# Half of the routed experts' gate/up as products of rounded parts and rests, with part of the down rest on GpSimd

## What was changed

Of the eight chunks of gate/up, chunks 0 to 3 become three float32r products each; chunks 4 to 7 stay plain. ScalarE rounds the first half of the gate/up weights one expert ahead and the first half of the transposed tokens, VectorE makes the rests, in place over the weights. The down rest is made half by VectorE, half by GpSimd. ScalarE writes both halves of y. GpSimd's order becomes down rest of e, scatter of e-1, gather of e+4. The last norm's vectors are loaded near the end of the loop. Buffers move for it.

```diff
-    xgT = [at(f"xgT{i}", 136 + 4 * i, DK, CAP) for i in range(2)]
-    y = [at(f"y{i}", 144 + 4 * i, D) for i in range(2)]
+    xg = [at(f"xg{i}", kb, D) for i, kb in enumerate((128, 132, 172, 176))]
+    xgT_hi = [at(f"xgT_hi{i}", 144 + 6 * i, DK, CAP, dt=F32R) for i in range(2)]
+    xgT_lo = [at(f"xgT_lo{i}", 147 + 6 * i, DK, CAP, dt=F32R) for i in range(2)]
+    xgT_rest = [at(f"xgT_rest{i}", 145.5 + 6 * i, 4, CAP) for i in range(2)]
+    over_xgT = at("over_xgT", 144, DK, CAP)
+    y = [at(f"y{i}", 164 + 4 * i, D) for i in range(2)]
     oh = [at(f"oh{i}", 182.5 + i, TB, CAP, dt=BF16) for i in range(AHEAD)]
-    h_sb = at("h_sb", 156, FE)
-    sg = at("sg", 157, FE)
-    hT = at("hT", 158, 2, CAP)
-    hT_hi = at("hT_hi", 158, 2, P, dt=F32R)
-    hT_lo = at("hT_lo", 159, 2, P, dt=F32R)
-    wd_hi = [at(f"wd_hi{i}", 96 + 8 * i, 2, D, dt=F32R) for i in range(2)]
-    wd_lo = [at(f"wd_lo{s}", 24 * s + 16, 2, D, dt=F32R) for s in range(SLOTS)]
+    h_sb = at("h_sb", 180, FE)
+    sg = at("sg", 186.5, FE)
+    hT = at("hT", 188.5, 2, CAP)
+    hT_hi = at("hT_hi", 188.5, 2, P, dt=F32R)
+    hT_lo = at("hT_lo", 189.5, 2, P, dt=F32R)
+    w_hi = [at(f"w_hi{i}", kb, 2048, dt=F32R) for i, kb in enumerate((136, 96, 156, 104))]
+    w_lo = [at(f"w_lo{s}", 24 * s, 24 * KB // 4, dt=F32R) for s in range(SLOTS)]
...
+    Wgu_lo, Wd_lo = zip(*[weights(w) for w in w_lo])
+    def half(view, j):
+        return view[:, :, 4 * j:4 * j + 4, :]
+    def gu_hi(n, j):
+        return w_hi[(3 * n + j) % 4][:, :].rearrange("p (g k f) -> p g k f", g=2, k=4)
+    def d_hi(n):
+        return w_hi[(3 * n + 1) % 4][:, :].rearrange("p (k n) -> p k n", k=2)
...
-        sp.wait_ge(v_filled, NO_V["yd", TB - 1, 1] + 1)
-        for name, dst, src in (("g2", g2, a["ln2_g"]), ("b2", b2, a["ln2_b"])):
-            sp.dma_start(dst[:, :], src[0].partition_broadcast(P)).then_inc(loaded[name], 16)
...
+        def lo_half(e, n):
+            pool.wait_ge(d_his, e + 1)
+            s = (n + 2) % SLOTS
+            pool.tensor_tensor(Wd_lo[s][:, 1, :], Wd[s][:, 1, :], d_hi(n)[:, 1, :], ALU.subtract).then_inc(d_lo_p, 1)
         def scatter_e(e, n, first=False):
-            pool.wait_ge(y_s, e + 1)
-            pool.wait_ge(y_v, e + 1)
+            pool.wait_ge(y_made, 2 * e + 2)
...
+        def expert(e, n, first=False, last=False):
+            lo_half(e, n)
+            if not first:
+                scatter_e(e - 1, n - 1, first=isinstance(e, int) and e - 1 < 2)
+            if not (isinstance(e, int) and e >= E - AHEAD):
+                gather_e(e + AHEAD, n + AHEAD)
+        run_experts(pool, expert)
+        scatter_e(E - 1, E - 1)
...
+        def gu_rounded(n, j):
+            act.activation(gu_hi(n, j), half(Wgu[(n + 2) % SLOTS], j), ACT.Copy).then_inc(gu_his, 1)
         shared_silu(0)
         shared_silu(1)
         scores_of(TB - 1)
...
         shared_silu(2)
         shared_hT(1)
         shared_silu(3)
+        act.wait_ge(gu_loaded[2], 32)
+        act.wait_ge(v_filled, NO_V["gu", TB - 1] + 1)
+        gu_rounded(0, 0)
         shared_hT(2)
         shared_hT(3)
+        act.wait_ge(x1_stored, 16 * TB)
         def finish_y(e, n, first=False):
-            act.wait_ge(down_summed, e * 2 + 1)
             if not first:
                 act.wait_ge(scattered[n % 2], y_free(e, n))
-            act.activation(y[n % 2][0:CAP, 0:512], bank[5][0:CAP, :], ACT.Copy, scale=slot_weight(n % UNROLL)).then_inc(y_s, 1)
+            for j in range(2):
+                act.wait_ge(down_summed, e * 2 + (1 + j))
+                act.activation(y[n % 2][0:CAP, j * 512:(j + 1) * 512], bank[5 + j][0:CAP, :], ACT.Copy,
+                               scale=slot_weight(n % UNROLL)).then_inc(y_made, 1)
         def transpose_x(e, n):
             act.wait_ge(xgT_summed, e * 2 + 1)
-            act.activation(xgT[n % 2][:, 0:4, :], slots4(bank[2]), ACT.Copy).then_inc(xgT_s, 1)
-        def expert(e, n, first=False, last=False):
-            act.wait_ge(d_loaded[(n + 2) % SLOTS], (e - n % SLOTS) * 4 + 16)
-            if isinstance(e, int) and e < 2:
+            act.activation(xgT_hi[n % 2][:, 0:4, :], slots4(bank[2]), ACT.Copy).then_inc(xgT_his, 1)
+        def round_gu(e, n):
+            s = (n + 2) % SLOTS
+            act.wait_ge(gu_loaded[s], (e - n % SLOTS) * 8 + 32)
+            if isinstance(e, int) and e < 3:
                 emptied_v(act, ("yd", TB - 1, 1))
             else:
-                act.wait_ge(down_summed, e * 2 - 2)
-            act.activation(wd_hi[n % 2][:, :, :], Wd[(n + 2) % SLOTS], ACT.Copy).then_inc(hi_made, 1)
+                act.wait_ge(down_summed, e * 2 - 4)
+            gu_rounded(n, 0)
+        def expert(e, n, first=False, last=False):
+            if not last:
+                round_gu(e + 1, n + 1)
             act.wait_ge(gu_summed, e + 1)
             if not first:
                 act.wait_ge(h_made, e)
             act.activation(sg[0:CAP, :], bank[0][0:CAP, 0:FE], ACT.Silu).then_inc(silu_made, 1)
             if not last:
                 transpose_x(e + 1, n + 1)
+            act.wait_ge(d_loaded[(n + 2) % SLOTS], (e - n % SLOTS) * 4 + 16)
+            act.activation(d_hi(n), Wd[(n + 2) % SLOTS], ACT.Copy).then_inc(d_his, 1)
             if not first:
                 finish_y(e - 1, n - 1, first=isinstance(e, int) and e - 1 < 2)
             act.wait_ge(hT_summed, e + 1)
...
-        for b in range(1, TB):
-            shared_add(b)
+        def gu_rest(e, n, j):
+            dve.wait_ge(gu_his, e + 1)
+            s = (n + 2) % SLOTS
+            dve.tensor_tensor(half(Wgu_lo[s], j), half(Wgu[s], j), gu_hi(n, j), ALU.subtract).then_inc(gu_los, 1)
+        gu_rest(0, 0, 0)
+        shared_add(1)
+        shared_add(2)
+        shared_add(3)
         def indices(buf, done):
             weight_of(bank[1][0:CAP, 0:COLS], buf).then_inc(done, 1)
             index_of(bank[1][0:CAP, 0:COLS], buf).then_inc(done, 1)
-        def finish_y(e, n, first=False):
-            dve.wait_ge(down_summed, e * 2 + 2)
-            if not first:
-                dve.wait_ge(scattered[n % 2], y_free(e, n))
-            dve.tensor_scalar(y[n % 2][0:CAP, 512:1024], bank[6][0:CAP, :], slot_weight(n % UNROLL), None, ALU.mult).then_inc(y_v, 1)
         def transpose_x(e, n):
+            dve.wait_ge(xgT_his, e + 1)
+            dve.tensor_tensor(xgT_lo[n % 2][:, 0:4, :], slots4(bank[2]), xgT_hi[n % 2][:, 0:4, :],
+                              ALU.subtract).then_inc(xgT_los, 1)
             dve.wait_ge(xgT_summed, e * 2 + 2)
-            dve.tensor_copy(xgT[n % 2][:, 4:8, :], slots4(bank[3])).then_inc(xgT_v, 1)
+            dve.tensor_copy(xgT_rest[n % 2][:, :, :], slots4(bank[3])).then_inc(xgT_los, 1)
         def make_slots(e, n):
             if not first and not (tail and e + AHEAD - 1 >= E):
                 make_indices(e + (AHEAD - 1), n + AHEAD - 1)
-            dve.wait_ge(hi_made, e + 1)
-            s = (n + 2) % SLOTS
-            dve.tensor_tensor(wd_lo[s][:, :, :], Wd[s], wd_hi[n % 2][:, :, :], ALU.subtract).then_inc(lo_made, 1)
+            if not last:
+                gu_rest(e + 1, n + 1, 0)
             dve.wait_ge(silu_made, e + 1)
             if not first:
                 dve.wait_ge(hT_summed, e)
                 transpose_x(e + 1, n + 1)
             if not tail:
                 make_slots(e + AHEAD, n + AHEAD)
-            if not first:
-                finish_y(e - 1, n - 1, first=isinstance(e, int) and e - 1 < 2)
+            dve.wait_ge(d_his, e + 1)
+            s = (n + 2) % SLOTS
+            dve.tensor_tensor(Wd_lo[s][:, 0, :], Wd[s][:, 0, :], d_hi(n)[:, 0, :], ALU.subtract).then_inc(d_lo_v, 1)
             dve.wait_ge(hT_hi_made, e + 1)
             dve.tensor_tensor(hT_lo[:, :, 0:CAP], slots4(bank[4])[:, 0:2, :], hT_hi[:, :, 0:CAP], ALU.subtract).then_inc(hT_lo_made, 1)
...
         def down_e(e, n, first=False):
-            pe.wait_ge(lo_made, e + 1)
+            pe.wait_ge(d_lo_v, e + 1)
+            pe.wait_ge(d_lo_p, e + 1)
             pe.wait_ge(hT_lo_made, e + 1)
             if not first:
-                pe.wait_ge(y_s, e)
-                pe.wait_ge(y_v, e)
+                pe.wait_ge(y_made, e * 2)
             s = (n + 2) % SLOTS
             for j in range(2):
                 cols = slice(j * 512, (j + 1) * 512)
                 summed(bank[5 + j][:, :], [pair for k in range(2) for pair in (
-                    (hT_hi[:, k, :], wd_hi[n % 2][:, k, cols]), (hT_hi[:, k, :], wd_lo[s][:, k, cols]),
-                    (hT_lo[:, k, :], wd_hi[n % 2][:, k, cols]))]).then_inc(down_summed, 1)
+                    (hT_hi[:, k, :], d_hi(n)[:, k, cols]), (hT_hi[:, k, :], Wd_lo[s][:, k, cols]),
+                    (hT_lo[:, k, :], d_hi(n)[:, k, cols]))]).then_inc(down_summed, 1)
+        def gate_up_half(e, n, j):
+            if j:
+                w = half(Wgu[(n + 2) % SLOTS], 1)
+                for k in range(4):
```

(72 more changed lines are left out.)

## What the kernel has to compute

```python
def swiglu(h, wg, wu, wd):
    return (jax.nn.silu(h @ wg) * (h @ wu)) @ wd
...
    def expert_block(acc, blk):
        tok, wt, e = blk
        y = swiglu(xt_pad[tok], w_gate[e], w_up[e], w_down[e]) * wt[:, None]
        return acc.at[tok].add(y), None
```

## Where the time went without the edit

| | before |
|---|---|
| median of 3 runs | 1091.46 us (1090.03 to 1092.06) |
| span of the profiled execution | 1087.7 us |
| PE busy | 1011.2 us (93%) |
| PEld busy | 574.1 us (53%) |
| DVE busy | 555.9 us (51%) |
| ACT busy | 361.9 us (33%) |
| POOL busy | 317.3 us (29%) |
| chain that ended last: share of PE | 83% |
| POOL, earlier subtraction 128x1024 to float32r (L547), mean of 8 | 2564 ns |
| POOL, gather (L599) and scatter (L605), mean of 64 | 2218 and 1485 ns |
| PE busy, DMA share from 400 to 1000 us | 100%, 0.92 to 0.95 |
| granted clock of TensorE from 300 to 1000 us | 1.00 |

### Its profile

How to read it: one execution, slowest core, us unless ns; L and a number is a source line. 1 busy time by engine, 2 the same in 40 slices (tenths; PEclk the granted TensorE clock), 3 DMA queues, 4 the chain that set the end, 5 groups by cost and what they waited for, 6 DMA issues and landing times.

```text
span 1087.7 us, 12167 instructions
## 1 busy us (share of the span) xinstructions
PE 1011.2 (93%) x3798; PEld 574.1 (53%) x3798; DVE 555.9 (51%) x1118; ACT 361.9 (33%) x592; POOL 317.3 (29%) x191
## 2 busy tenths in 40 slices
PE   5997997999999999999999999999999999999940
PEld 3653864545544555555555555555555555565520
DVE  1359997905763444444444444444444444444327
ACT  1344135732211333333333333323232333333312
POOL 0345160000003233333333333333324243424115
PEclk8996997999999999999999999999999999999975
DMA  9800016054053799999999999899989999999443
GB/s 342 298 1 0 1 34 248 1 216 172 20 221 113 267 338 340 339 329 347 333 341 333 347 329 344 319 345 321 343 322 342 324 338 329 338 332 342 126 111 152
DMA packets 53709, 272.88 MB, mean 251 GB/s; under 512 B 11144, under 2 KB 12424, under 8 KB 28464
## 3 DMA queue, kind: packets, MB, share of 16 engines
q1 hardware_dynamic: 35552, 230.77, 54.8%
q0 software_dynamic: 16048, 39.90, 14.4%
q10 hardware_dynamic: 2080, 1.86, 0.6%
HBM read 255.68 MB, written 33.57 MB: 266 GB/s over the span
## 4 chain that ended last, share of the span: by engine, by line
PE 83%; DVE 12%; DMA 2%; ACT 1%; issue 1%; SPq 0%; DVEq 0%; POOLq 0%; ACTq 0%
PE bank L1347 75%; PE bank L1352 8%; DVE sel L996 2%; DVE sel L981 2%; DVE top L992 2%; DMA w_in<-in_w_in 1%; DVE sh_acc L1331 1%; DMA y_rows<-y,idx_u 1%; DVE bn L1317 0%; DVE mmax L1007 0%; DVE sh_acc L1314 0%; DVE lg L1046 0%; ACT pmT L689 0%; DMA yr<-y_rows 0%; DVE lg L1049 0%
## 5 line engine op out<-in xcount | busy, mean ns | idle before, releaser
L1347 PE MATMUL bank<-W,xgT 128*96 128x512 f32 x1024 | 450.1, 592 | 0.7 <-DVE xgT L1238 0.7
L1347 PEld LDWEIGHTS bank<-W,xgT 128*96 128x96 f32 x1024 | 164.1, 165 | 239.4 <-issue 239.4
L605 POOL DMA_INDIRECT y_rows<-y,idx_u x64 | 95.0, 1485 | 444.0 <-DVE idx_u L1178 360.1
L1259 DVE TENSOR_TENSOR wd_lo<-W,wd_hi 128x2048 fp32r<-128x2048 f32 x64 | 146.7, 2292 | 80.5 <-ACT wd_hi L867 80.5
L599 POOL DMA_INDIRECT xg<-x_rows,idx_u x64 | 142.0, 2218 | 27.6 <-issue 19.6
L871 ACT ACTIVATE sg<-bank 96x256 f32<-96x256 f32 x64 | 24.3, 380 | 302.7 <-PE bank L1347 302.7
L867 ACT ACTIVATE wd_hi<-W 128x2048 fp32r<-128x2048 f32 x64 | 121.8, 1903 | 1.1 <-issue 1.1
L1263 DVE TENSOR_TENSOR h_sb<-sg,bank 96x256 f32<-96x256 f32 x64 | 26.8, 418 | 180.4 <-ACT sg L871 180.4
L1234 DVE TENSOR_SCALAR y<-bank,w_slot 96x512 f32<-96x512 f32 x64 | 47.8, 747 | 118.8 <-PE bank L1347 118.8
L1347 PE MATMUL bank<-wd_hi,hT_hi 128*128 128x512 f32 x256 | 105.8, 413 | 0.9 <-DVE hT_lo L1271 0.9
L1347 PE MATMUL bank<-wd_hi,hT_lo 128*128 128x512 f32 x256 | 100.4, 392 | 0.0
(11 more groups left out here) (222 smaller groups left out, 1124.0 us busy)
## 6 DMA issues: line engine op xcount, KB each, us to landing
W<-in_w_e_gate SPq DMA_DIRECT2D x64, 1024.0 KB, 8.8
W<-in_w_e_up SPq DMA_DIRECT2D x64, 1024.0 KB, 13.2
W<-in_w_e_down SPq DMA_DIRECT2D x64, 1024.0 KB, 5.8
w_in<-in_w_in SPq DMA_DIRECT2D x4, 1024.0 KB, 20.9
y_rows<-zeros POOLq DMA_DIRECT2D x8, 512.0 KB, 7.6
w_out_sb<-in_w_out SPq DMA_DIRECT2D x1, 4096.0 KB, 12.8
yr<-y_rows SPq DMA_DIRECT2D x8, 512.0 KB, 6.1
X<-in_x SPq DMA_DIRECT2D x4, 512.0 KB, 10.4
```

The source lines that it names most:

```text
L605: pool.indirect_dma_start(out=y_dram[buf][:, :], out_offset=bass.IndirectOffsetOnAxis(ap=idx_u[0:CAP, ibuf:ibuf + 1], axis=0), in_=y[buf][ ...
L1259: dve.tensor_tensor(wd_lo[s][:, :, :], Wd[s], wd_hi[n % 2][:, :, :], ALU.subtract).then_inc(lo_made, 1)
L1347: return pe.matmul(dst, lhsT, rhs, start=start, stop=stop)
```

## Forecast, written ahead of the run

TensorE was taken to set the expert loop's pace, with the DMA near its limit: 1091.5 - 42 (gate/up) + 1 (DMA) + 2 (start) + 1 (end) = 1053.5; predicted 1053 us, between 1045 and 1066.

## Timing with the edit

About level: a run takes 0.16% less time than it did.

The changed kernel takes 1089.36 us (median of 20 runs, 1084.42 to 1091.96), the kernel before 1090.31 us (20 runs). The ratio is 0.9984 with a 95% interval of 0.9976 to 0.9991: 0.16% faster, 1 to 2 us, where 38 us were forecast. The profiled execution has a span of 1087.5 us beside 1087.7 us before.

The account below looks back on a forecast made before the run.

Parts of the forecast that it names:

- The price of the products: TensorE's gate/up: four plain chunks 3.43 us plus twelve rounded products 2.79 us, 6.22 instead of 6.87 us an expert.
- the DMA term: Weight loads in the expert loop: packets fill 94.4%, same bytes need about 10.2 us an expert; 1 us allowed in sum.
- The slack: Weight loads: issued some 24 us before first use, landing after 13.5 us, so a small deficit is absorbed.
- Off the path: Other engines' added work in the expert loop: ScalarE about 6.4, VectorE 6.3, GpSimd 6.5 us, all under 10.3.
- The rival named in the prediction: Expert loop: DMA already delivers all it can, stalls on weights keep the period, 1095 us; slower was given 0.04.
- The start and end costs: Start: rounding and rest queued before the shared expert's copies, 2 us; end: ScalarE makes both halves of last y, 1 us.

Follow-up runs that it names:

- the most relieved one: Changed kernel with only rounded by rounded products in the split chunks, the whole down rest on VectorE and gate/up loads issued earlier; 1076.25 us, ratio 0.9867.
- only the rounded products: Changed kernel with one of three products (rounded by rounded) in each of the four split chunks, all copies, rests and transfers kept; 1079.74 us, ratio 0.9901.

## Review

### Why the prediction was wrong

- **The price of the products was right.** Four chunks as three rounded products each were forecast to bring gate/up from 6.87 to 6.22 us an expert; the changed kernel's chain shows 6.22 us. With half of the up weights left out, the changed kernel ran at 10.29 us an expert and took 1054.1 us, near the time that had been forecast for the full one (1053 us).

- **The step that failed was the DMA term.** The prediction took the share of time that packets fill (94.4%) as the share of a capacity, concluded that the same bytes need 10.2 us an expert, just what TensorE would take, and allowed 1 us. The term was some 35 us: that is what leaving out half of the up weights gave back. The DMA had no 6% to give: from 400 to 1000 us the share rose to 95.4% in the changed kernel and to 96.5% in the most relieved one, and the rate stayed at 334 GB/s, against 335 before. Between 500 and 700 us the changed kernel got 57.48 MB of weights at 336 GB/s in all, the kernel before 57.99 MB at 339 GB/s. The 60 experts that are loaded inside the loop take from the first issue of an up load at 352 us to the last landing of one at 1015 us: 663 / 60 = 11.05 us each, about the pace of the kernel before (10.9 us from one expert's loads to the next, where the prediction had read at most 10.8). TensorE's old pace and the DMA's stood side by side, and that hid the second limit.

- **The main cause of the result: the loop is held by the rate at which the weights arrive.** With 0.5 MB of 3 MB left out per expert, the changed kernel fell from 1089.4 to 1054.1 us; the same cut in the kernel before changed nothing (1090.0 us, ratio 0.9997). With all bytes kept and 118 us of TensorE's work taken off as well, it stayed at 1079.7 us, and with GpSimd relieved and the loads issued earlier besides, at 1076.3 us. So of the 35 us between 1089.4 and 1054.1 us, 22 stay with all bytes even where the engines and the queue are eased; the other 13 go with the easing. The last up load lands at 1014 to 1024 us in every kernel that loads all weights.

- **What speed remained came from the lead of the loads.** Four experts' weights are in their slots before the loop. A faster loop eats this lead: the loads are issued earlier, but land after 24.2 us (31.4 in the kernel with less work on TensorE, no rest on GpSimd and earlier gate/up loads at once) where the median was 13.2 us. That is worth 14 us once (1090.3 to 1076.3 us), not 0.65 us an expert: from the last up landing to the end of the profiled execution it is 72.5 us in the kernel before and 60.2 us in the most relieved one, while the landing itself stays at 1015 us.

- **The slack was too generous.** The prediction had a load issued some 24 us before its first use, about what lies between the end of one expert's gate/up and the rounding of the weights that come into its slot (3 x 10.3 - 6.2 = 24.7 us). But gate and up leave only behind the down load of the expert before (603.33, 603.87 and 604.30 us), some 3.5 us later. Where no load was late, with half of the up weights left out, the last up load left at 963.34 us and its rounding began at 983.55 us: 20.2 us. With the gate/up loads issued first the kernel took 1082.6 us, 8 us less.

- **"Off the path" was wrong for GpSimd.** Its rest was priced at 2.56 us; it took 3.27 us, and it held up VectorE's one-hot table (up to 2.44 us in place of 0.55), for which TensorE waited 19.6 us in 600. Behind one of these stops TensorE's granted clock also fell to half (0.50 from 551.0 to 553.4 us), and the gate/up there took 7.51 us in place of 6.22. With the whole down rest on VectorE the kernel took 1080.6 us, 8 us less. This gain of 8 us, the 8 us of the earlier loads and the 9 us of TensorE's lighter work do not add up: together they are 13 us, as all draw on the same lead. How the wait of TensorE turns into a later last landing (1024.1 us against 1014 to 1017 us in the other kernels with all bytes) is argued, by slots that come free later, and was not tried alone. Part of it arises at the loop's start: from 350 to 400 us the DMA moved 258 GB/s in the changed kernel, 280 in the kernel before and 266 with the rest on VectorE.

- **The rival named in the prediction was the right one.** It said that the DMA already delivers all it can and that the loop keeps its period through stalls on weights, at 1095 us. The time came out 6 us under it. The start and end costs, forecast as 3 us, came out as 3.3 us: the first silu begins at 353.2 instead of 351.8 us, and from the last silu to the end it is 50.3 instead of 48.4 us.

### What to carry to other kernels

When the busiest engine runs without a gap and the loads also never pause, check both limits: compare the bytes a microsecond with the landing times and leave out some of the bytes in one trial and some of the compute in another. A share of busy packets below 100% need not be headroom: here 94% was none. Work that is saved on one of two equal limits brings next to nothing; here it paid only together with fewer bytes.

### What the runs showed of the hardware

- The rate of 1 MB weight loads beside indirect gathers and scatters stayed at 334 to 338 GB/s from 400 to 1000 us in all kernels with full loads, whether the median up load took 13 or 31 us. Slices of 2.5 us in the DMA view of the kernel before reach 419 GB/s and more, so the mean is not the peak; what holds it down is open, as no run changed the gathers or the packets alone. The Trainium skill, "DMA: Bandwidth & Descriptors", section "Bandwidth", gives 425 GB/s for one core alone with a 16 MB transfer, and 341 GB/s with one of 1 MB, both issued from GpSimd, where this case's weight loads are issued from SyncE. This case's mean, with many 1 MB loads in flight beside gathers and scatters, is near the second; no run here shows why.
- The packets' share stood at 93.6% before and 95.4% after (400 to 1000 us, both queues) for 335 and 334 GB/s. With half of up left out it was 89.1% at 297 GB/s, with more packets for fewer bytes (37450 for 178.4 MB against 35953 for 200.6 MB in the changed kernel). The share follows the rate only loosely.
- A GpSimd subtraction and a VectorE operation with two inputs in SBUF did not run together: the subtraction took 3.82 us when it started second and 2.35 us when it started first, and then VectorE's table took 1.80 us in place of 0.54. Two VectorE operations with an input in PSUM, at 613.23 and 613.69 us beside the same subtraction, took their usual 0.55 and 0.54 us.
- TensorE's granted clock fell where it waited: in the stretches of 200 us it was 0.88 to 0.91 of full speed (the 2.4 GHz level) with only the rounded products, where TensorE was busy for 173 to 177 us, and 1.00 where it had no gap (half of up left out). With only the rounded products TensorE still stood idle for 23 to 27 us of each 200, so it had time to spare; in the changed kernel one such fall, behind a stop of 2.12 us, made a gate/up 1.3 us longer.
